# A two-layer encoder trunk: feed-forward chunks in the order 2, 0, 1, 3, and v before c in layer 1's last four tiles

### What does this kernel compute?

```python
def rmsnorm(x, g):
    xf = x.astype(jnp.float32)
    y = xf * lax.rsqrt(jnp.mean(xf * xf, axis=-1, keepdims=True) + EPS)
    return (y * g.astype(jnp.float32)).astype(x.dtype)
...
def odd_mixer(h, w_in, fourier_w, v_ln_g, v_ln_b, spatial_w, spatial_b, w_out):
    z = h @ w_in                                                    # (B, S, 1536)
    c = z[..., :D_C]
    uv = jax.nn.gelu(z[..., D_C:], approximate=False)
    u, v = uv[..., :D_D], uv[..., D_D:]
    yc = fourier_mix(c, fourier_w)
    yd = spatial_gating(u, v, v_ln_g, v_ln_b, spatial_w, spatial_b)
    return jnp.concatenate([yc, yd], axis=-1) @ w_out

def swiglu(h, w_gate, w_up, w_down):
    return (jax.nn.silu(h @ w_gate) * (h @ w_up)) @ w_down
...
    for l in range(DEPTH):
        h = rmsnorm(x, mix_norm_g[l])
        ...                                       # x = x + mixer(h), even or odd
        h = rmsnorm(x, ffn_norm_g[l])
        x = x + swiglu(h, ffn_w_gate[l], ffn_w_up[l], ffn_w_down[l])
    return rmsnorm(x, final_norm_g)
```

### Which lines change?

The first feed-forward chunk becomes tiles 16 to 23 (`FIRST` is 16), in both layers. Each engine's part of its norm is moved, in the loop over the projection's tiles, from tiles 25 and up to tiles 17 to 26. Loads into a projection buffer that a tile of the first chunk held wait for that tile's norm as well. In layer 1's input projection the last four tiles ran c for all four, and then u and v in turn; now they run v, v, c, c, u for two tiles at a time, and then the last two u.

```diff
-ORDER = (3, 0, 1, 2)
+ORDER = (2, 0, 1, 3)
...
+FIRST = 8 * ORDER[0]
+CHUNKED = list(range(FIRST, FIRST + 8)) + [ORDER[st] * 8 + i for st in (1, 2, 3) for i in WOVEN]
...
                 sp.wait_ge(E.xo_out[k], (0, held[-1]))
+                if FIRST <= held[-1] < FIRST + 8:
+                    sp.wait_ge(E.hb, (1, held[-1] - FIRST))
...
+            if t >= FIRST + 8:
+                sp.wait_ge(E.hb, (3, t - FIRST - 8))
...
     def run_out(l):
         for t in range(NT):
             out_proj(l, t)
-            if t >= 27:
-                tr(2 * l + 1, t - 27)
-        for pos in (5, 6, 7):
-            tr(2 * l + 1, pos)
+            if 0 <= t - FIRST - 3 < 8:
+                tr(2 * l + 1, t - FIRST - 3)
...
-            if w < NT:
-                if T_ < 8:
+            if T_ < 8:
+                if w < NT:
                     cproj(w)
-                elif j == 0:
-                    for i in range(4):
-                        cproj(w + i)
-                uproj(T_ - 1, j)
-                vproj(w)
+                    uproj(T_ - 1, j)
+                    vproj(w)
+            elif w in (28, 29):
+                for i in range(2):
+                    vproj(2 * w - 28 + i)
+                for i in range(2):
+                    cproj(2 * w - 28 + i)
+            if T_ == 8:
+                uproj(7, j)
...
-            if t >= 27:
-                tr_bottom(nn, t - 27)
-            if t >= 26:
-                stt(nn, t - 26)
-        tr_bottom(nn, 5)
-        stt(nn, 6)
-        tr_bottom(nn, 6)
-        stt(nn, 7)
-        tr_bottom(nn, 7)
+            if 0 <= t - FIRST - 3 < 8:
+                tr_bottom(nn, t - FIRST - 3)
+            if 0 <= t - FIRST - 2 < 8:
+                stt(nn, t - FIRST - 2)
...
     def gate(t, b):
+        dve.wait_ge(E.gelu, ("u", t // 4, 3))
         dve.wait_ge(E.sgu, t)
```

More of the change, by code:

```diff
@@ L26 @@
 PW = 261
-ORDER = (3, 0, 1, 2)
+ORDER = (2, 0, 1, 3)
 WOVEN = (0, 4, 1, 5, 2, 6, 3, 7)
 NATURAL = list(range(NT))
-CHUNKED = list(range(24, 32)) + [ORDER[st] * 8 + i for st in (1, 2, 3) for i in WOVEN]
+FIRST = 8 * ORDER[0]
+CHUNKED = list(range(FIRST, FIRST + 8)) + [ORDER[st] * 8 + i for st in (1, 2, 3) for i in WOVEN]
 NORM = (NATURAL, CHUNKED, NATURAL, CHUNKED)
@@ L437, in x_of @@
         if n % 2 and pos < 8:
-            return self.xo[n // 2][XO[n // 2][24 + pos]]
+            return self.xo[n // 2][XO[n // 2][FIRST + pos]]
         return self.xin[xin_slot(n, pos)]
@@ L1013, in run_out @@
                 s += 1
-            if t >= 25:
-                root(nn, t - 25)
-        root(nn, 7)
+            if 0 <= t - FIRST - 1 < 8:
+                root(nn, t - FIRST - 1)
         for n in (2, 3, 4):
@@ L1592, in sq @@
         if n % 2 and pos < 8:
-            act.wait_ge(E.opj, (n // 2, 24 + pos))
+            act.wait_ge(E.opj, (n // 2, FIRST + pos))
         else:
@@ L1739, in run_out @@
                 ln_step(1, 2 * t + 1)
-            if t >= 27:
[L1741 to L1747, removed]
+            if 0 <= t - FIRST - 3 < 8:
+                tr_top(2 * l + 1, t - FIRST - 3)
+            if 0 <= t - FIRST - 1 < 8:
+                sq(2 * l + 1, t - FIRST - 1)
     def ffn(l):
@@ L1906, in act_program @@
                     sq(2, u + 3)
-            if w < NT:
-                if T_ < 8:
+            if T_ < 8:
+                if w < NT:
                     c_out(w)
[L1910 to L1914, removed]
+                    u_gelu(T_ - 1, j)
+                    v_gelu(w)
+            elif w in (28, 29):
+                for i in range(2):
+                    v_gelu(2 * w - 28 + i)
+                for i in range(2):
+                    c_out(2 * w - 28 + i)
+            if T_ == 8:
+                u_gelu(7, j)
             if 0 <= w - 4 < NT:
```

### Where does the old version spend its time?

The page is one execution under the profiler, slowest core; times in us unless marked ns, Lnnn a source line. Parts: engine busy times, 40 slices in busy tenths (PEclk is TensorE's granted clock), DMA queues, the critical chain, the costliest instruction groups (busy, mean ns, idle before and its releaser), DMA issues.

```text
span 2635.8 us, 33403 instructions; the slowest of 8 cores (2611.9 to 2635.8 us)
## 1 busy us (share of the span) xinstructions
PE 2409.8 (91%) x12232; PEld 1136.0 (43%) x12232; DVE 1694.1 (64%) x2765; ACT 1001.0 (38%) x1836; POOL 592.9 (22%) x826
## 2 busy tenths in 40 slices
PE   4998678798999999999999989979899999999998
PEld 2444433333434434444444438434344444444443
DVE  2479863677567657556648987357756766665664
ACT  3554720342144234224326635034324424533441
POOL 3345000521131022021028980023210001001001
PEclk9999889899999999999999999989999999999999
DMA  8997599988785777677598644978666465556345
GB/s 181 202 193 123 126 264 316 214 191 228 242 221 193 258 211 256 215 241 235 195 262 207 165 116 120 306 260 171 156 253 221 169 235 197 193 193 237 141 170 194
DMA packets 236035, 545.36 MB, mean 207 GB/s; under 512 B 26464, under 2 KB 154720, under 8 KB 228320
## 3 DMA queue, kind: packets, MB, share of 16 engines
q1 hardware_dynamic: 164624, 495.46, 57.1%
q0 software_dynamic: 71248, 47.76, 13.7%
HBM read 450.65 MB, written 140.25 MB: 224 GB/s over the span
## 4 chain that ended last, share of the span: by engine, by line
PE 68%; DVE 14%; DMA 9%; issue 2%; POOL 2%; SPq 2%; ACT 1%; DVEq 0%; ACTq 0%; POOLq 0%
PE ps L173 68%; DVE sb_G L173 5%; DVE sb_X L173 4%; SPq L183 2%; DMA xres<-sb_X 2%; DMA xres<-sb_xo 2%; DVE sb_Wt L173 1%; DMA sb_w_in<-ev_w_in 1%; DVE sb_hTs L173 1%; DVE sb_hb L173 1%; DMA sb_xin<-xres 1%; DVE sb_slot L173 1%; DMA sb_slot<-wds 1%; POOL sb_vrs L173 1%; DMA ydr<-sb_U 1%
## 5 line engine op out<-in xcount | busy, mean ns | idle before, releaser
L173 PE MATMUL ps<-sb_hTs,sb_slot 128*128 128x512 bf16 x4592 | 1030.1, 383 | 61.6 <-DVE sb_X L173 28.4
L173 DVE TENSOR_TENSOR sb_X<-sb_X,ps 128x512 f32<-128x512 f32 x752 | 508.1, 685 | 597.2 <-PE ps L173 581.3
L173 PEld LDWEIGHTS ps<-sb_hTs,sb_slot 128*128 128x128 bf16 x4592 | 445.1, 99 | 641.0 <-issue 58.2
L173 ACT ACTIVATE sb_X<-ps 128x512 f32<-128x512 f32 x616 | 367.2, 596 | 598.2 <-PE ps L173 581.9
L173 PE MATMUL ps<-sb_slot,sb_G 128*128 128x512 bf16 x2464 | 549.5, 382 | 10.7 <-DVE sb_X L173 6.7
L173 PEld LDWEIGHTS ps<-sb_slot,sb_G 128*128 128x128 bf16 x2464 | 239.8, 98 | 295.2 <-DVE sb_X L173 9.2
L173 POOL TENSOR_SCALAR sb_rs<-sb_ss 128x1 f32<-128x1 f32 x128 | 48.3, 377 | 1163.7 <-ACT sb_hb L173 982.3
L173 PE MATMUL ps<-sb_hT,sb_w_in 128*128 128x512 bf16 x1024 | 236.0, 383 | 17.1 <-DMA sb_w_in<-ev_w_in 8.4
L173 DVE TENSOR_TENSOR sb_G<-sb_X 128x512 bf16<-128x512 f32 x264 | 188.9, 715 | 9.1
L173 DVE TENSOR_TENSOR sb_G<-sb_G 128x512 bf16<-128x512 bf16 (+1 forms) x372 | 177.5, 478 | 12.6
L173 DVE SCALAR_TENSOR_TENSOR sb_hb<-sb_xin,sb_rs,sb_gain 128x1024 bf16<-128x1024 f32 x112 | 150.8, 1347 | 44.8 <-POOL sb_rs L173 44.8
(11 more groups left out here) (119 smaller groups left out, 2283.3 us busy)
## 6 DMA issues: line engine op xcount, KB each, us to landing
sb_slot<-gud SPq DMA_DIRECT2D x130, 896.0 KB, 7.3
sb_slot<-wds SPq DMA_DIRECT2D x56, 1408.0 KB, 8.2
sb_xin<-xres SPq DMA_DIRECT2D x80, 512.0 KB, 5.9
xres<-sb_xo SPq DMA_DIRECT2D x64, 512.0 KB, 8.7
sb_X<-xres SPq DMA_DIRECT2D x64, 512.0 KB, 9.9
sb_xin<-x SPq DMA_DIRECT2D x32, 512.0 KB, 6.3
sb_xo<-x SPq DMA_DIRECT2D x32, 512.0 KB, 9.7
xres<-sb_X SPq DMA_DIRECT2D x32, 512.0 KB, 11.7
```

What stands on the lines that cost most here:

```text
L173: op = operation(*args, **kw)
```

### How fast was the old version?

| what | before |
|---|---|
| time, median of 3 runs (lowest to highest) | 2647.06 us (2639.0 to 2696.65) |
| time of the profiled execution | 2637.25 us |
| its span on the slowest core (of 2611.9 to 2635.8) | 2635.8 us |
| TensorE busy | 2409.8 us (91%) |
| VectorE busy | 1694.1 us (64%) |
| ScalarE busy | 1001.0 us (38%) |
| GpSimd busy | 592.9 us (22%) |
| chain that ended last: TensorE, VectorE, DMA | 68%, 14%, 9% |

### What was expected?

The prediction took TensorE to bound the kernel, busy 2409.8 of 2635.8 us, so only idle or low-clock stretches could be won. Sum: 2647 - 14 - 14 - 3 - 4 + 4 = 2616 us, range 2602 to 2634.

### What happened to the run time?

New time over old: 0.9965, so close to no change.

The changed kernel took 2632.57 us (median of 13 runs) against 2642.7 us for the kernel before (13 runs). The ratio is 0.9965, with a 95% interval of 0.995 to 0.998: some 9 us were won, and 31 us were forecast (2647 to 2616). The profiled execution took 2631.29 us, and its span on the slowest core is 2630.3 us. TensorE's recorded busy time there is 2390.9 us, against 2409.8 us on the slowest core before, but the two are different cores, and the trace of this one holds 12010 matmul records where the other holds 12232. As a mean of all 8 cores TensorE is busy for 2396 us in both kernels: the change took idle time away and no work.

A forecast was written before the change was run, and what follows sets the result against it.

The forecast's parts named there:

- The gaps: Idle stretches behind both layers' output projections, 17.2 us in layer 0: about 14 us go in each layer.
- The giving back: 4 us added back to the sum for VectorE's longer work per tile and the first weight loads.
- VectorE's longer tiles: In the projection, VectorE gets about 5 us per tile against TensorE's 3.9 us for four tiles; within the 4 us.
- the first weight loads: Feed-forward weight loads, till now hidden by the wait, have about 9 us to land; within the 4 us.
- a rival: DMA saturated in layer 0's projection, VectorE stalls on stores, weights late in both layers: about 2655 us; no separate chance.
- v first: Before the Fourier stage, projecting v first starts GpSimd's chain some 10 us sooner; counted as 4 us won.
- the clock: TensorE's granted clock, 0.50 then 0.81 around layer 0's gap: keeping it high wins about 3 us over both layers.

### Why the forecast had the direction right and the size wrong

**The main cause.** The changed kernel's 2632.57 us lie just inside the forecast's range of 2602 to 2634 us, but the gain is a third of the one forecast. The forecast's sum took 4 us back for what the earlier norm costs elsewhere; the runs show about 19 us. The change shortens the two stretches behind the output projections by 31 us (17.1 to 1.6 us and 17.0 to 1.6 us), and the other stages of the two profiled executions give about 26 us of it back (3.6 us of that are the transposes, which only moved). The largest single item is 11.3 us in layer 0's projection, and about 7.4 us of it is a wait for residual stores. The first blocks of `hTs`, which the transposed tiles are copied into, lie over the buffers of projection tiles 11 to 15, and the earlier first copy met the store of tile 15 still under way. With the first copies waiting only for the store of the tile under them, instead of five stores, that stage fell from 72.8 to 65.4 us. With the norm three tiles later and all waits kept, it fell to 67.2 us.

**The gaps were sized rightly.** The forecast said that of 17.2 us three transposes and one wait of about 1.9 us would stay. The wait measured 1.6 us. The transposes, four of them rather than three (one more stood right behind the last product), are now inside the projection at 0.45 us each. That leaves 14 us per layer, as forecast.

**The giving back was sized at 4 us, and this is the step that failed.** It counted VectorE's longer tiles and the first weight loads. What the runs showed:

- The wait for the stores was not in the sum. The forecast had it as a rival: with DMA saturated, the earlier norm stalls VectorE on the stores that free its buffers and the weights land late, which would end at about 2655 us. Both happened, at a smaller price, and belonged in the sum; the stall was 7.4 us. In the changed kernel (slowest core) tile 15's residual was added at 402.39 to 403.61 us, but its store was issued only at 422.86 us: SyncE's program works in order, and in these 19 us it issued six older stores and six loads first and stood for 7.4 us before loads that wait for earlier stores. Then the store took 13.67 us to land. The queue had been as late in the kernel before: it waited 29.4 us in total for residual stores between 370 and 480 us on the same core (29.1 us in the changed kernel). There the first copy came eight tiles later, after the stores, and nothing was lost by it. The Trainium skill says in DMA: Bandwidth & Descriptors, section Anatomy of one DMA — SWDGE (gpsimd) path, that a DMA's semaphore wait is served on the sequencer that issues it; the 7.4 us that SyncE stood agree.
- VectorE's longer tiles cost 2.7 us in each layer, 5.4 us in both, and so by themselves more than the 4 us. The waits for the normalised tile are 1.25, 0.71 and 0.71 us in layer 1's projection, where no store interferes. With them and the four transposes, that projection grew by 4.9 us. The forecast's own figures, 5 us on VectorE against 3.9 us on TensorE for four tiles, make 4.4 us a layer, and it had entered 4 us for both layers and the weights. TensorE's waits for that tile in layer 1's projection, slowest core (us in total, times, longest):

```profile
PE ps L174 <- DVE sb_hb L174: 2.7, 3, 1.3
```

- The second item of feed-forward weights came late in both layers, 3.2 and 3.0 us as means of the cores (4.29 and 3.25 us on the slowest). It can be loaded only when the projection has ended, TensorE needs it 9.7 us after it starts, and on the slowest core it took 13.38 us to land. Where the raw weights that GpSimd loads at the same time were held back as well, layer 1's wait fell from 2.8 to 0.3 us.

Together that is 7.4 + 5.4 + 6.2 = 19 us instead of 4, an estimate from these waits and stages. The 15 us too little, the 4 us that v first did not earn and the 3 us that the clock did not give, both below, make 22 us, about what the forecast was off (31 us against 9).

**The clock gave nothing.** The forecast counted 3 us for TensorE's clock, since the gaps would no longer bring it down. But TensorE's busy time, as a mean of all cores, stayed at 2396 us, because the new waits bring the clock down as well: the granted clock in the changed kernel, slowest core, by stretches of 10 us (busy us of each engine with its count, then the clock, the DMA share and GB/s):

```profile
430.00:440.00 10.00, 1.09 (x9) 1.06 (x11) 3.27 (x4) 1.89 (x4) 0.81 (x2) 0.69 1.00 323
440.00:450.00 10.00, 10.00 (x49) 4.58 (x49) 5.30 (x6) 3.22 (x7) 2.31 (x4) 0.79 1.01 347
...
500.00:510.00 10.00, 8.60 (x32) 3.58 (x33) 2.63 (x5) 3.31 (x6) 5.18 (x9) 0.83 1.27 147
```

Around the end of the wait for the stores, at 436.55 us, the clock is at 0.69 and 0.79 (some of each stretch at 1.2 GHz, the lower level), and around the end of the wait for the second weight item, at 501.40 us, at 0.83.

**v first was counted at 4 us and earned none.** The stretch up to the first Fourier product took 213.9 us with v first and 212.2 us before; with c put back first it took 211.4 us against 213.3 us on the same four cores. The forecast had seen that GpSimd is busy 9 us of every 10 there, and its last tiles still take 4.2 us each. It had not seen that VectorE takes the statistics behind gates that wait for products behind TensorE's last projections: VectorE stood 3.58 us for such a product until 1557.54 us, the last three tiles' statistics come only from 1558.15 us on, and GpSimd was busy for only 4.27 us between 1550 and 1560 us. So the early v is not even begun early. That it earns nothing is shown; why is read from the trace.

**What stays open.** The runs do not say whether v first costs 2 us or nothing. Of the 3.8 us that layer 1's first chunk grew by, the wait for the weights is 3.0 us, and TensorE's waits for VectorE's `sb_X` grew by 0.6 us (means of the cores, 10.7 to 11.3 us); why these grew is open.

### What carries over to other kernels?

When work is pulled forward to fill a gap, list every wait that it carries along and ask when each was last satisfied at the new time, not at the old one: here one wait that covers five buffers cost nothing as long as it came late, and 7.4 us once it came early. Loads that had the gap to land in become visible when it closes, so their time to landing belongs in the sum. And before reordering a producer, follow its consumer's program in order: if the consumer stands behind something that is still last, the early product only waits.

### What did the runs show that was not expected?

- The wait for a residual store stopped two engines at once (9.36 us on VectorE, 15.03 us on ScalarE), and a finished tile's store was issued 19 us after its data was ready, only 7.4 us of it spent in waits and the rest in issuing older transfers; the landing, 13.67 us, was the shorter part.
- Closing the gap did not spare TensorE the low clock: in layer 0 a wait of 4.29 us left the ten us around its end at 0.83, where the gap of 17 us had left 0.81 behind it.
- Holding back GpSimd's loads of raw weights made a load that SyncE issues land in 8.1 us instead of 12.2 us (layer 0), and in layer 1 cost nothing.
